# Overflow blocks of a routed expert layer: row load, and in the second layer the store, made conditional

### Which function is being tuned?

```python
N_EXPERTS, TOP_K, EXPERT_HIDDEN, D_MODEL, SEQ = 32, 2, 256, 1024, 512

def hierarchical_moe(h, w_rg, b_rg, w_re, b_re, w_gate, w_up, w_down):
    ...
    expert_id = (g_sel[:, None] * EXPERTS_PER_GROUP + top_i).reshape(-1)
    token_id = jnp.repeat(rows, TOP_K)
    order = jnp.argsort(expert_id)
    ...
    def expert_block(args):
        xb, e = args
        hid = jax.nn.silu(xb @ w_gate[e]) * (xb @ w_up[e])
        return hid @ w_down[e]

    ys = lax.map(expert_block, (xs, blk_e)).reshape(P, D)
    ys = ys * slot_gate[:, None].astype(ys.dtype)
    out = jax.ops.segment_sum(ys, slot_tok, num_segments=N + 1)[:N]
    return out.reshape(B, S, D)
```

### Which lines change?

A block over asks `some` for its first chunk. If that is 0, its row load is skipped (in both layers, except for the first three loads, which fill the three buffers), and in the second layer the store of its result too. In the first layer the result is always stored. The transposes and products of the block are still done, on what the buffer held.

```diff
+    def held(self, n):
+
+        o = self.blocks[n] - N_EXPERTS
+        if o < 0:
+            return {}
+        return dict(cond=self.c.sp.value_load(self.R.some[0:1, ds(o, 1)], min_val=0, max_val=1))
+
     def load_rows(self, n):
-        self.c.sp.dma_start(self.XB[n % 3][:], self.XS[ds(self.blocks[n] * ROWS, P), :]).then_inc(*self.c.xb_in[n % 3].up())
+        kw = self.held(n) if n > 2 else {}
+        self.c.sp.dma_start(self.XB[n % 3][:], self.XS[ds(self.blocks[n] * ROWS, P), :],
+                            **kw).then_inc(*self.c.xb_in[n % 3].up())
+
+    def store_rows(self, n, s):
+        kw = self.held(n) if self.layer else {}
+        self.c.sp.dma_start(self.YS[ds(self.blocks[n] * ROWS, P), :], self.YB[n % 2][:],
+                            **kw).then_inc(s.y_stored[n % 2], 16)
...
             sp.wait_ge(s.y_copied, 2 * n + 2)
-            sp.dma_start(self.YS[ds(self.blocks[n] * ROWS, P), :], self.YB[n % 2][:]).then_inc(s.y_stored[n % 2], 16)
+            self.store_rows(n, s)
```

### What does the profiler show before the change?

The page is one execution under the profiler, slowest core; times in us unless marked ns, Lnnn a source line. Parts: engine busy times, 40 slices in busy tenths (PEclk is TensorE's granted clock), DMA queues, the critical chain, the costliest instruction groups (busy, mean ns, idle before and its releaser), DMA issues. The chain is left out here.

```text
span 7418.4 us, 54996 instructions
## 1 busy us (share of the span) xinstructions
PE 5752.0 (78%) x20581; PEld 3234.0 (44%) x20581; DVE 2622.8 (35%) x5578; ACT 1201.1 (16%) x2352; POOL 591.8 (8%) x607
## 2 busy tenths in 40 slices
PE   6957586687666866989867777777788967899998
PEld 2433232333332322545336565566544545554443
DVE  0053111102511111000016666666624876444333
ACT  0042000102300010000013333333300123100000
POOL 0000000000000000000001111111100011112111
PEclk9968688897778887999977777777779988999999
DMA  5112376221126735221210000000034356997775
GB/s 176 68 38 71 138 313 276 82 97 46 55 93 249 302 137 191 84 101 64 96 29 18 20 20 20 20 18 20 14 119 101 94 152 186 265 253 263 280 281 195
DMA packets 448602, 936.14 MB, mean 126 GB/s; under 512 B 58193, under 2 KB 231249, under 8 KB 426065
## 3 DMA queue, kind: packets, MB, share of 16 engines
q1 hardware_dynamic: 382274, 769.03, 30.7%
q0 software_dynamic: 41472, 151.01, 6.0%
q10 hardware_dynamic: 24592, 12.58, 0.6%
HBM read 881.13 MB, written 152.06 MB: 139 GB/s over the span
## 5 line engine op out<-in xcount | busy, mean ns | idle before, releaser
L293 PE MATMUL PS<-HT,W 128*128 128x512 f32 x1792 | 798.1, 606 | 95.7 <-PEq L109 95.7
L2668 PE MATMUL PS<-HT,UT 128*128 128x384 f32 x2048 | 686.1, 496 | 13.2 <-DVE UT L2800 13.2
L2700 PE MATMUL PS<-W,room 128*128 128x512 f32 x1536 | 661.1, 593 | 3.3 <-DVE room L2881 3.3
L293 PEld LDWEIGHTS PS<-HT,W 128*128 128x128 f32 x1792 | 347.9, 195 | 527.1 <-issue 525.6
L315 DVE COPY stage<-PS 128x512 f32<-128x512 f32 (+1 forms) x102 | 63.5, 622 | 1389.5 <-PE PS L293 955.6
L2668 PEld LDWEIGHTS PS<-HT,UT 128*128 128x128 f32 x2048 | 397.6, 196 | 287.7 <-issue 20.9
L1128 PE MATMUL PS<-W,XT 128*64 128x512 f32 x1536 | 402.0, 683 | 145.3 <-issue 145.3
L2700 PEld LDWEIGHTS PS<-W,room 128*128 128x128 f32 x1536 | 292.4, 190 | 371.9 <-issue 371.9
L290 PE MATMUL PS<-W,HT 128*128 128x512 f32 x896 | 393.3, 602 | 35.1 <-PEq L109 35.1
L230 PE MATMUL PS<-ident,xn 128*128 128x128 f32 x240 | 50.5, 378 | 321.4 <-DVE xn L215 321.4
L326 ACT ACTIVATE stage<-PS 128x512 f32<-128x512 f32 x102 | 70.8, 695 | 1393.0 <-PE PS L293 953.4
(11 more groups left out here) (495 smaller groups left out, 8874.9 us busy)
## 6 DMA issues: line engine op xcount, KB each, us to landing
W<-in_w_exp_gate SPq DMA_DIRECT2D x96, 1024.0 KB
W<-in_w_exp_up SPq DMA_DIRECT2D x96, 1024.0 KB
WD<-in_w_exp_down SPq DMA_DIRECT2D x96, 1024.0 KB
W<-in_w_in SPq DMA_DIRECT2D x42, 2048.0 KB
W<-in_expert_u SPq DMA_DIRECT2D x512, 128.0 KB, 8.3
W<-in_expert_v SPq DMA_DIRECT2D x32, 2048.0 KB, 9.1
XB<-XS SPq DMA_DIRECT2D x48, 512.0 KB, 11.9
YS<-YB SPq DMA_DIRECT2D x48, 512.0 KB, 11.4
```

The costliest lines, as they stand in the source:

```text
L293: t = pe.matmul(ps, c.W[n][:, d, m * P:(m + 1) * P], h[:, d, 0:width], start=(d == 0), stop=(d == ND - 1))
L2668: t = pe.matmul(c.PS[e % 2][:, 0:self.DENSE], self.UT[e % self.AHEAD][:, d, :], c.HT[:, d, P:S], start=(d == 0), stop=(d == ND - 1))
L2700: t = pe.matmul(c.PS[2 * tt + col][:], self.GE[n % 3][:, q, (tt - 1) * P:tt * P], self.V[n % 2][:, q, col * BANK:(col + 1) * BANK], start= ...
```

### How fast was the old version?

| | value |
|---|---|
| median of 3 runs | 7425.61 us (7420.59 to 7431.84) |
| the profiled execution | 7420.15 us, span 7418.4 us |
| TensorE busy | 5752.0 us (78% of the span) |
| VectorE, ScalarE, GpSimd busy | 2622.8, 1201.1, 591.8 us |
| granted TensorE clock, mean | 0.849 |
| expert stage of the first layer | blocks from about 881.7 us on |
| expert stage of the second layer | blocks to about 2653.9 us |
| in 2300 to 2500 us, second layer: TensorE busy | 158.31 of 200 us, clock 0.87 |
| in 2300 to 2500 us: share of the DMA engines, rate | 0.79, 315 GB/s |
| TensorE idle ahead of the up product, 2290 to 2660 us | 72.8 us in 14 waits, the longest 5.9 us |

### What happened to the run time?

New time over old: 0.996, so close to no change.

The changed kernel takes 7399.38 us in the median of 10 runs (7389.28 to 7409.55), the kernel before 7429.85 us beside it (7419.54 to 7439.35). The ratio is 0.996, with a 95% interval of 0.9952 to 0.9968: 30 us less, between 24 and 36. The span of the traced execution fell from 7418.4 to 7395.1 us, the two stretches of expert blocks (first up product to the end of the last down product) from 383.3 to 373.6 and from 387.9 to 377.4 us.

The account below looks back on a forecast made before the run. In the expert stages TensorE was taken to wait for up weights, bound by the in-order DMA queue. Queue 17.5, last store 1 and clock 1.5 summed to 20 us: 7405.5 us, range 7395 to 7417 (8 chances in 10).

Parts of the forecast that it names:

- The queue's term: Expert stages, DMA queue: each skipped row load ahead of awaited up weights saves 1.25 us, 17.5 us in all.
- The stores' term: Second layer's skipped stores: 0 us behind the weights; only the last, awaited by the gather, gives perhaps 1 us.
- The read: Register read for the condition of the row loads: falls while the queue is full and costs nothing.
- The way to the slower side: SyncE's issue, not the queue, bounds the weights: conditions delay 14 weight loads by 21 us, to 7447 us; slower 0.03.
- The clock's term: First products after a wait run at TensorE's lower clock; shorter waits may sometimes spare some, 1 to 2 us in all.

### Why was the prediction right, and where its sum was short?

**Main cause.** The change is 30 us faster (24 to 36) because 14 loads of 512 KB are gone from SyncE's queue, where each stood right ahead of up weights that TensorE waits for. With only these loads skipped and every store made, the kernel took 7392.27 us against 7422.55 before, ratio 0.9957; with only the stores skipped, 7421.99 us, ratio 0.9999. Added instead of skipped, one such load per turn cost 15 us (8 to 22). In the traces 17.6 us of the gain are the queue's own time, about 8 come from TensorE's clock behind the shortened waits, and 1.7 from the last store.

The forecast was 7405.5 us, 20 us less than the 7425.6 known then, with a range of 7395 to 7417. 7399.38 lies in it, but the gain was 30 us, and 20 is outside its interval (24 to 36). That the time landed well inside the range is partly luck: the kernel before took 7429.85 us beside the changed one, and 30 us off the 7425.6 would have been 7395.6, at the range's edge. The way to the gain was right and one term of the sum was too small, the clock's: 1 to 2 us forecast, about 8 measured. In each turn of three blocks (two of experts, then one over) TensorE waits twice for weights: ahead of the first and of the second up product. The terms of the forecast, one by one:

**The queue's term held.** One row load stands ahead of the weights of the second up product in 7 turns of each layer; its skip was forecast at 14 x 1.25 = 17.5 us. The time from the first up product of a turn to the second, which this queue sets, went from 18.86 us (mean of the three traces without a skipped row load) to 17.60 (mean of the two with), and to 20.16 with one load more: 14 x 1.26 = 17.6 us. The Trainium skill, page "DMA: Bandwidth & Descriptors", section "Queues, rings and completion order", says that on each DMA engine descriptors are consumed in ring order; the trace agrees, as a load that nobody needed held up the product that waits for the weights behind it by 1.26 us, and 512 KB at the 416 GB/s that the DMA engines moved in such a wait are 1.26 us.

**The stores' term held.** Seven of the eight skipped stores were forecast at nothing, as they stand behind the weights and the queue runs empty after them; with the stores alone skipped the second wait stayed at 4.93 us (5.06 before). The last one, which the gather of the results waits for, was forecast at 1 us and gave 1.7: the gather started 1.70 us after ScalarE's last copy instead of 3.41.

**The read costs nothing, as forecast.** SyncE must read a register before each conditional load. With the condition read and the load made, the kernel took 7420.48 us against 7422.55 (0.9987 to 1.0005), and the interval between the products stayed at 18.85 us, though the weights were issued 0.6 us later. The way to the slower side that was named, 21 us for the reads, didn't come.

**The clock's term was too small.** TensorE runs at its lower clock right after a wait; a shorter wait was to spare some of this "now and then", 1 to 2 us in all. It was about 8. The second up product of a turn took 9.40 us in the mean of the three traces with the old wait and 8.79 in the two with the shorter one (7.09 where TensorE came to it at work). This product lies on the path, since the up weights of the next turn's first block are only issued when it, and the down product and copies behind it, are done; the interval that holds it, from its start to the next turn's first up product, fell from 31.22 to 30.55 us. That is 0.67 us, and there are 12 such intervals: 12 x 0.67 = 8.0 us. Behind the last turn's second product of each layer the rest of the stage took as long as before (28.4 us). The intervals scatter from turn to turn, so this is 8 us give or take 3 (one standard error), and the split between queue and clock is less sure than the total. Sum: 17.6 + 1.7 + 8.0 = 27.3 us. Taken as a whole, the two stretches of expert blocks lasted 774.1 us in the mean of the three traces with every row load and 749.1 in the two without: 24.9 us less, or 26.6 with the last store. The 30 us measured have an interval of 24 to 36; what the other 3 are, if they are anything, isn't shown.

How the clock does it, in windows of the trace. First the kernel before, around a second up product that started at 2523.95 us after 4.85 us of waiting (columns: stretch; its length, then busy time of TensorE, its weight loads, VectorE, ScalarE, GpSimd; granted clock, share of the DMA engines, GB/s):

```profile
2519.10:2523.90 4.80, 0.00 (x0) 0.00 (x0) 1.29 (x2) 0.00 (x0) 0.00 (x0) 0.92 1.00 416
2523.90:2526.90 3.00, 2.95 (x8) 1.12 (x10) 0.00 (x0) 0.00 (x0) 0.00 (x0) 0.50 1.03 411
2526.90:2529.90 3.00, 3.00 (x8) 0.80 (x6) 0.00 (x0) 0.00 (x0) 0.00 (x0) 0.50 0.78 320
2529.90:2532.90 3.00, 3.00 (x16) 1.12 (x14) 0.00 (x0) 0.00 (x0) 0.00 (x0) 0.98 0.05 14
```

All through the wait the DMA engines are full (share 1.00, 416 GB/s): TensorE waits for the queue. After it the clock is at its lower level, 0.50 or 1.2 GHz, for 6 us, with 8 matmuls in 3 us; then it is back near 2.4 GHz, with 16. In the last stretch the queue has run empty (14 GB/s). Now the kernel in which only row loads are skipped, around a product that started at 2408.43 us after 2.87 us of waiting:

```profile
2405.40:2408.30 2.90, 0.16 (x2) 0.00 (x0) 1.29 (x2) 0.00 (x0) 0.00 (x0) 1.00 0.99 414
2408.40:2412.40 4.00, 3.97 (x20) 1.69 (x22) 0.00 (x0) 0.00 (x0) 0.00 (x0) 1.00 1.04 413
```

```profile
2408.43 7.09 PE L1143 MATMUL PS<-W,XT 128*64 128x512 f32 x32 [2.87 <-issue]
```

The clock never fell, and the product took 7.09 us. Of 28 second waits in the two kernels with skipped row loads, the 4 shortest, 2.9 to 3.0 us, ended so. That it is TensorE's standing still that costs the time, and that it lies on the path, is shown by the kernel before with spare products through this wait: the real product took 7.09 us 14 times of 14, and the interval behind its start fell from 31.22 to 28.93 us, by as much as the product. Turn by turn it shows too: in the five traces with one row load or none there, the interval grows by 0.9 to 1.2 us for each us of the second product (12 turns each, correlation 0.77 to 0.90); with one load added, where the product varied least, the correlation was 0.14. That the 8 us of the change are of this kind rests on one more pair: with the wait filled in both, the interval was 28.93 us without the change and 29.16 with it. The Trainium skill, page "TensorE: Matmul & The Clock Gate", section "HAM oscillation — how this bites in real kernels", describes groups of matmuls that each start cold, as a wait for DMA ahead of each has let the array's clock down. The trace agrees: the granted clock is 0.50 behind the wait of 4.85 us above.

**Where the first wait stays.** The first up product of each turn also waits (5.3 to 5.7 us, means of eight traces) and is also slow (9.0 to 9.2 us). No load of an empty block stands ahead of its weights, so the change left it. Its length, I think, isn't on the path, because the second product's weights land when the queue has moved them, whatever TensorE does in between; no run tested this by itself.

### What carries over to other kernels?

Price a transfer by what stands behind it in its queue: here, ahead of weights that are waited for, 512 KB cost 1.26 us each, and where the queue then runs empty nothing, but for the last one, which a consumer waits for. Make what isn't needed conditional there first; the register read cost nothing here while the queue still had work. And when a wait of TensorE shrinks, look at what the work right behind it costs in the trace after waits of different length: here the clock gave about 8 us on top of the queue's 17.6.

### What did the runs show of the hardware that I had not expected?

- The cost of a wait in clock grows with the wait only up to a point. Over the 84 second waits of six kernels, the up product took 7.09 us after the 4 waits below 3 us, 8.5 to 8.8 after the 19 of 3.0 to 4.15, 8.4 to 10.1 (mean 9.6) after the 30 of 4.6 to 5.4, and 8.4 to 9.9 (mean 9.39) after 5.4 to 7.4 us with the load added. So shortening a wait of 5 us to 3.9 gave back 0.6 us, and lengthening it to 6.25 took nothing more.
- A spare product of a 128x128 identity with 512 columns in f32 took 0.88 us at the higher clock (8 in 7.03 us), while the up product does 16 of a 128x64 operand with 512 columns in 7.09 us, 0.44 us each.
- The skipped last store gave back more than I had allowed for, though its condition is read in the open: 1.70 us from the last copy to the gather, against 3.41 with the store made.
